# State-space stretch of a transformer block: where angles, sines, low parts, input products and modulation sums are made

**Profile.** The page is one execution under the profiler, slowest core; times in us unless marked ns, Lnnn a source line. Parts: engine busy times, 40 slices in busy tenths (PEclk is TensorE's granted clock), DMA queues, the critical chain, the costliest instruction groups (busy, mean ns, idle before and its releaser), DMA issues.

```text
span 4070.5 us, 73504 instructions
## 1 busy us (share of the span) xinstructions
PE 3896.7 (96%) x30344; PEld 3623.0 (89%) x30344; DVE 2419.1 (59%) x3404; ACT 1675.2 (41%) x2349; POOL 804.2 (20%) x595
## 2 busy tenths in 40 slices
PE   6999999899999988999999999999999999989997
PEld 6777678899999978999999999999899997778887
DVE  5999977643677677555555555543333333657556
ACT  4223345644355576333344334432222223243674
POOL 4878764044300000000000000000000002213223
PEclk9999999999999999999999999999999999999999
DMA  5877774354455544555555455532523223214323
GB/s 213 307 302 281 300 278 142 123 195 166 176 186 186 186 132 146 186 185 186 215 216 206 176 206 185 186 124 94 166 101 103 103 85 130 97 63 145 114 105 134
DMA packets 142741, 695.06 MB, mean 171 GB/s; under 512 B 44384, under 2 KB 54752, under 8 KB 62816
## 3 DMA queue, kind: packets, MB, share of 16 engines
q1 hardware_dynamic: 89952, 641.77, 43.7%
q10 hardware_dynamic: 52608, 50.74, 3.8%
HBM read 672.54 MB, written 19.92 MB: 170 GB/s over the span
## 4 chain that ended last, share of the span: by engine, by line
PE 78%; DVE 14%; issue 3%; ACT 3%; DMA 1%; POOL 1%; ACTq 0%; DVEq 0%; SPq 0%; POOLq 0%
PE banks L422 50%; PE banks L2250 17%; DVE w_lo L400 2%; DVE pq L1356 1%; DVE banks L1346 1%; PE banks L2161 1%; PE banks L2318 1%; PE banks L2421 1%; DVE banks L1333 1%; PE banks L2487 1%; PE banks L2462 1%; DVE rq L1392 1%; ACT gw L739 1%; PE banks L2337 1%; DMA heads_d<-stg 1%
## 5 line engine op out<-in xcount | busy, mean ns | idle before, releaser
L422 PE MATMUL banks<-h_hi,w_hi 128*128 128x256 f32 (+1 forms) x6176 | 1651.6, 289 | 53.6 <-DVE w_lo L400 15.7
L422 PE MATMUL banks<-h_hi,w_lo 128*128 128x256 f32 (+1 forms) x6176 | 1627.7, 285 | 0.0
L422 PE MATMUL banks<-h_lo,w_hi 128*128 128x256 f32 (+1 forms) x6176 | 1627.4, 285 | 0.0
L392 ACT CAST w_hi<-ring 128x1024 fp32r<-128x1024 f32 x986 | 985.6, 1049 | 1061.6 <-PE banks L2250 454.1
L400 DVE TENSOR_TENSOR w_lo<-ring,w_hi 128x1024 fp32r<-128x1024 f32 x810 | 1007.3, 1276 | 538.9 <-ACT w_hi L392 535.3
L422 PEld LDWEIGHTS banks<-h_hi,w_hi 128*128 128x128 f32 x6176 | 1117.0, 190 | 114.7 <-issue 85.2
L422 PEld LDWEIGHTS banks<-h_hi,w_lo 128*128 128x128 f32 x6176 | 1112.4, 190 | 13.2 <-issue 0.5
L422 PEld LDWEIGHTS banks<-h_lo,w_hi 128*128 128x128 f32 x6176 | 1109.8, 189 | 11.7
L400 POOL TENSOR_TENSOR w_lo<-ring,w_hi 128x1024 fp32r<-128x1024 f32 x176 | 445.5, 2535 | 1620.3 <-ACT w_hi L392 1618.7
L2250 PE MATMUL banks<-wp_hi,w_hi 128*128 128x256 f32 x2048 | 576.4, 281 | 5.4 <-DVE wp_lo L1629 5.1
L2250 PE MATMUL banks<-wp_hi,w_lo 128*128 128x256 f32 x2048 | 576.1, 281 | 0.0
(11 more groups left out here) (388 smaller groups left out, 4316.7 us busy)
## 6 DMA issues: line engine op xcount, KB each, us to landing
ring<-in_stream_dram SPq DMA_DIRECT2D x555, 1024.0 KB, 4.8
spare<-in_stream_dram SPq DMA_DIRECT2D x30, 1024.0 KB, 5.7
cst<-in_stream_dram SPq DMA_DIRECT2D x23, 1024.0 KB, 5.8
g_in<-g_out ACTq DMA_DIRECT2D x8, 1024.0 KB, 6.7
g_out<-stage ACTq DMA_DIRECT2D x31, 256.0 KB, 2.6
heads_d<-stg ACTq DMA_DIRECT2D x4, 1024.0 KB, 8.8
hb<-heads_d ACTq DMA_DIRECT2D x8, 512.0 KB, 3.9
X<-in_x_in_dram SPq DMA_DIRECT2D x2, 1024.0 KB, 7.2
```

Source lines behind the costliest of these rows:

```text
L392: act.copy(w_hi[:, t.par, s], weights(t.slot)[:, s]).then_inc(hi_done, 1)
L422: m = pe.matmul(bank(b, e - a, a), w[:, t.par, k], x(k)[:, a:e], start=first and a == 0, stop=last and e == n, skip_group_check=e - a < n)
```

**Old kernel.**

| what | before |
|---|---|
| time, three runs | 4033.06, 4033.31, 4020.36 us (median 4033.06) |
| profiled execution | span 4070.5 us (its own time is not among the three) |
| busy over the span | PE 96%, DVE 59%, ACT 41%, POOL 20% |
| stretch of the 64 units | about 100 to 586 us of the span |
| PE there, by line: union of busy time | dense L422 235.0, modulation L2061 115.1, input products L2035 70.9, output L2081 60.8, turns L2069 23.3 us |
| phases on DVE (L1255 to L1263), 120 to 590 us | 58.6 us for 7 groups of 8 units, 8.4 each |
| output coefficients on DVE (L1277 to L1284) | 38.1 us for 7, 5.4 each |
| GpSimd, rotation ops (L1112, L1113, L1115) | 101.4 + 86.2 + 89.8 us for 60 units |
| ScalarE waiting for a weight tile, 100 to 600 us | 100.4 + 37.1 + 20.9 us |
| SyncE waiting for TensorE before a load, 100 to 590 us | 218.0 + 213.3 us |

**Task.**

```python
# state-space part: 64 groups of 16 channels, 64 complex states each, both directions
lam_bar = jnp.exp(lam * step)
bu = jnp.einsum('bsgc,gnc->bsgn', u, b_bar)                 # input products
_, states = lax.associative_scan(_ssm_combine, (a, bu), reverse=reverse, axis=1)
y = jnp.real(jnp.einsum('bsgn,gcn->bsgc', states, c_mat))
# modulation of the later layers: two vectors (c, c_ctx) against 2 x 2048 x 6144 weights
shift, scale, gate = jnp.split(s_lat @ w_mod[layer] + b_mod[layer], 3, axis=-1)
shift_c, scale_c, gate_c = jnp.split(s_ctx @ w_mod[layer] + b_mod[layer], 3, axis=-1)
```

**Modification.**

1. **Angles and sines.** VectorE tabulates 16 + 16 phases for a unit instead of sines. GpSimd adds them to the 256 phases and takes off the whole turns (three operations for a unit instead of six). ScalarE makes sine and cosine from these (Abs, Sin, Sin for each unit, three units ahead). `rot` has four buffers instead of three.
2. **Low parts.** In the stretch GpSimd makes both halves of every low part; VectorE makes none.
3. **Phases and coefficients** on VectorE take 4 and 5 operations instead of 10 and 8.
4. **Input products** of two units are issued together, alternating between them, and their buffers are waited for in pairs.
5. **Modulation sums** stay in one PSUM bank: the stationary vectors stand in a window of zeros that moves, so that each of 16 batches adds into its own two rows of four groups of 32. It is read out twice instead of 24 times, and turned once at the end, in the first gate tile, instead of 24 times in between.

```diff
 @@ ScalarE
-            def tables(c0):
-                act.wait_ge(S("phs_ready"), c0 + 1)
-                act.activation(tab[c0 % 2][:], ph[:, 0:2], ACT.Sin, scale=TURN).then_inc(S("tab_ready"), 1)
+            def rotate(u):
+                act.wait_ge(S("xph_ready"), u + 1)
+                if u >= 4:
+                    act.wait_ge(S("pq_ready"), u - 3)
+                x = xph[:, u % 2]
+                act.activation(aph[:, u % 2], x, ACT.Abs).then_inc(S("abs_ready"), 1)
+                act.activation(rot[:, u % 4, 1], x, ACT.Sin, scale=TURN)
+                act.wait_ge(S("abs_ready"), u + 1)
+                act.activation(rot[:, u % 4, 0], aph[:, u % 2], ACT.Sin, bias=V("halfpi"), scale=-TURN)\
+                    .then_inc(S("rot_ready"), 1)
...
-                hi_split(act, dense_slot(c0, 2))
-                mix_out(c0, 0)
-                hi_split(act, dense_slot(c0, 3))
-                mod_out(3 * c0)
-                mix_out(c0, 2)
...
+                for v in range(8):
+                    if v in (0, 1, 3, 4, 6):
+                        hi_split(act, mix_low(c0, v))
+                    if 8 * c0 + v + 3 < UNITS:
+                        rotate(8 * c0 + v + 3)
+                    if c0 == 5 and v == 1:
+                        mod_out(0)
+                    if v == 3 and c0:
+                        gelu(c0 - 1)
+                    if v in (0, 2, 3, 5, 6):
+                        mix_out(c0, v)
+            mod_out(1)
 @@ GpSimd
-            def rotation(u):
...
+            def phase(u):
...
+                if u >= 2:
+                    pool.wait_ge(S("rot_ready"), u - 1)
+                ta, tb = tab[c0 % 2][:, v, 0:16], tab[c0 % 2][:, v, 16:32]
+                pool.tensor_tensor(rt[:, 0], ta.unsqueeze(2).to_broadcast([P, 16, 16]),
+                                   tb.unsqueeze(1).to_broadcast([P, 16, 16]), ALU.add).then_inc(S("rt_ready"), 1)
+                pool.wait_ge(S("rt_ready"), 2 * u + 1)
+                pool.tensor_scalar(rt[:, 1], rt[:, 0], MAGIC, MAGIC, ALU.add, ALU.subtract).then_inc(S("rt_ready"), 1)
+                pool.wait_ge(S("rt_ready"), 2 * u + 2)
+                pool.tensor_tensor(xph[:, u % 2], rt[:, 0], rt[:, 1], ALU.subtract).then_inc(S("xph_ready"), 1)
...
                 if v in (0, 1, 3, 4, 6):
-                    lo_split(pool, mix_low(c0, v), 0)
+                    for h_ in (1, 0):
+                        lo_split(pool, mix_low(c0, v), h_)
                 if u + 3 < UNITS:
-                    rotation(u + 3)
+                    phase(u + 3)
 @@ VectorE, unit loop (phases and coefficients shortened as well)
-                if v in (0, 1, 3, 4, 6):
-                    lo_split(dve, mix_low(c0, v), 1)
 @@ TensorE
-            def bu(u):
+            def bu_pair(u):
...
                 if u >= 2:
-                    pe.wait_ge(S("bu_free"), u - 1)
+                    pe.wait_ge(S("bu_free"), u)
                 d, j = v // 4, v % 4
                 for f in range(2):
-                    m = pe.matmul(bank(4 + u % 2, T, f * T), b_st[s_, c0 % 2, d, f], qku[s_, 20 + c0],
-                                  start=True, stop=True)
-                m.then_inc(S("bu_done"), 1)
+                    for w in range(2):
+                        s_ = slice(32 * (j + w), 32 * (j + w) + 32)
+                        m = pe.matmul(bank(4 + (u + w) % 2, T, f * T), b_st[s_, c0 % 2, d, f], qku[s_, 20 + c0],
+                                      start=True, stop=True)
+                        if f:
+                            m.then_inc(S("bu_done"), 1)
...
-                if q % 4 == 0 and q:
-                    pe.wait_ge(S("mod_out"), q // 4)
+                if q == 64:
+                    pe.wait_ge(S("mod_out"), 1)
                 pe.wait_ge(tile_loaded[t.slot], t.loaded())
+                a = 30 - 2 * (q // 4 % 16)
                 for j in range(4):
-                    m = pe.matmul(banks[32 * j:32 * j + 32, 7, :], csp[:, 4 * (q % 4) + j], weights(t.slot)[:, 4 * j:4 * j + 4],
-                                  start=(q % 4 == 0), stop=(q % 4 == 3))
+                    m = pe.matmul(banks[32 * j:32 * j + 32, 7, :], csp[:, 4 * (q % 4) + j, a:a + 32], weights(t.slot)[:, 4 * j:4 * j + 4],
+                                  start=(q % 64 == 0), stop=(q in (63, 95)))
...
-                if v in (0, 2, 5) and q:
-                    pe.wait_ge(S("mix_read"), d)
-                    mod_turn(q // 4 - 1)
-                if u + 2 < UNITS:
-                    bu(u + 2)
                 if u and u % 2 == 0:
                     ssm_out(u - 2)
+                if u % 2 == 0 and u + 2 < UNITS:
+                    bu_pair(u + 2)
```

More of the change, by code:

```diff
@@ L242, in build @@
         c_st = place("c_st", [P, 2, 8, 32], F32, Dd + 14 * K)
-        rot = place("rot", [P, 3, 2, 16, 16], F32, Dd + 80 * K)
-        ph = place("ph", [P, 3, 8, 32], F32, Dd + 86 * K)
-        tab0 = place("tab0", [P, 2, 8, 32], F32, Dd + 89 * K)
+        rot = place("rot", [P, 4, 2, 16, 16], F32, Dd + 128 * K)
+        modrows = place("modrows", [P, 2, 512], F32, Dd + 136 * K)
+        pick = place("pick", [P, 32], F32, Dd + 140 * K)
+        xph = place("xph", [P, 2, 16, 16], F32, Dd + 80 * K)
+        aph = place("aph", [P, 2, 16, 16], F32, Dd + 82 * K)
+        ph = place("ph", [P, 4, 8, 32], F32, Dd + 84 * K)
+        tab0 = place("tab0", [P, 8, 32], F32, Dd + 89 * K)
         us2 = place("us2", [P, T], F32, Dd + 91 * K)
@@ L248, in build @@
         td = place("td", [P, 2, T], F32, TA + 8 * K)
-        tab1 = place("tab1", [P, 2, 8, 32], F32, TA + 14 * K)
+        tab1 = place("tab1", [P, 8, 32], F32, TA + 14 * K)
         tab = [tab0, tab1]
@@ L324, in build @@
         q1 = place("q1", [P, HEADS, T], F32, Dd + 112 * K)
-        csp = place("csp", [P, KC, 32], F32, Dd)
-        mtmp = place("mtmp", [P, 512], F32, Dd + 2 * K)
+        csp = place("csp", [P, KC, 62], F32, Dd)
         modf = mods[:].rearrange("p l m s -> p (l m s)")
@@ L552, in _, with mod_out @@
                     act.activation(s5w[:, 6:8], s5w[:, 4:6], ACT.Sin, scale=TURN).then_inc(S("s5_act"), 1)
-                if j == 6:
-                    tables(0)
             for j in range(4):
                 hi_split(act, Tile("v", j).next())
[L558 to L563, removed]
+                if j < 3:
+                    rotate(j)
+            def mod_out(r):
+                act.wait_ge(mm_done, (Tile("mix", MIX * 5 + mix_at(1, 1)), Tile("mix", MIX * 7 + mix_at(7, 1)))[r].done())
+                act.copy(modrows[:, r], bank(7)).then_inc(S("mod_out"), 1)
             def mix_out(c0, v):
@@ L586, in _, with mods_read @@
                     act.dma_start(c_st[:], ssm_c[c0 + 1]).then_inc(S("c_loaded"), 16)
-                hi_split(act, dense_slot(c0, 2))
-                mix_out(c0, 0)
-                hi_split(act, dense_slot(c0, 3))
-                mod_out(3 * c0)
-                mix_out(c0, 2)
[L592 to L610, removed]
+                for v in range(8):
[10 more added lines that the diff above has]
+            mod_out(1)
             act.dma_start(cst[:, _iota:], consts[:, _iota:]).then_inc(S("back"), 16)
+            def mods_read():
+                act.wait_ge(S("mod_turned"), 1)
+                act.copy(modf, bank(7, 192)).then_inc(S("mod_read"), 1)
             def squares(g):
@@ L634, in _ @@
                     act.wait_ge(S("pq_ready"), UNITS)
+                if j == 2:
+                    mods_read()
                 if j == 1:
@@ L1104, in rotation @@
                     pool.wait_ge(S("tab_ready"), c0 + 1)
[L1105 to L1116, removed]
+                if u:
+                    pool.wait_ge(S("xph_ready"), u)
+                if u >= 2:
[7 more added lines that the diff above has]
+                pool.tensor_tensor(xph[:, u % 2], rt[:, 0], rt[:, 1], ALU.subtract).then_inc(S("xph_ready"), 1)
             for j in range(4):
@@ L1120, in _ @@
                 if j < 3:
-                    rotation(j)
+                    phase(j)
+            pool.wait_ge(lo_done[1], N0["mix"] + 1)
             for u in range(UNITS):
@@ L1243, in _ @@
             TABV = V("tab", 0, 32)
-            def cols(a, c0):
-                return a[:, 8 * c0:8 * c0 + 8].unsqueeze(2).to_broadcast([P, 8, 32])
             def phases_dve(c0):
[L1251 to L1267, removed]
+                tb = TABV.unsqueeze(1).unsqueeze(1).to_broadcast([P, 2, 8, 32])
+                fr = small[:, 128:256].rearrange("p (f u) -> p f u", f=2)[:, :, 8 * c0:8 * c0 + 8]
+                L(dve.tensor_tensor(ph[:, 0:2], fr.unsqueeze(3).to_broadcast([P, 2, 8, 32]), tb, ALU.mult))
+                L(dve.tensor_scalar(ph[:, 2], ph[:, 0], MAGIC, MAGIC, ALU.add, ALU.subtract))
+                L(dve.tensor_tensor(ph[:, 0], ph[:, 0], ph[:, 2], ALU.subtract))
+                dve.tensor_tensor(tab[c0 % 2][:], ph[:, 0], ph[:, 1], ALU.add).then_inc(S("tab_ready"), 1)
             def coeffs_dve(c0):
@@ L1274, in coeffs_dve @@
```

(53 more changed lines are left out.)

**Outcome.** Run time went up by 0.68%.

The changed kernel takes 4051.96 us (median of 5 runs, 4043.11 to 4070.55) against 4025.15 us before (5 runs, 4020.36 to 4033.31): a ratio of 1.0068, 95% interval [1.0045, 1.0091]. It is slower, by about 27 us.

A forecast was written before the change was run, and what follows sets the result against it. VectorE and TensorE filled 60 us a group; TensorE would set the new pace at about 51 us, held to 53 to 56 by the stream. Eight groups save about 45 us: likeliest 3988 us, range 3962 to 4018.

The forecast's parts named there:

- the step from loads to pace: Stretch of 64 units: from summed engine loads per group, TensorE sets the pace at about 51 us, 7 to 8 less.
- The table loads: ScalarE in the stretch: sigmoids for gates switch tables at 1.28 us a load, putting ScalarE near 40 us before waits.
- The way to the other side: ScalarE's single queue and GpSimd's 4.8 us low parts: dense tiles wait 1.5 us each, clock falls, about 4045 us; slower 0.07.
- Two rivals: Experiments' theories B (GpSimd too slow with both halves) and C (paired input-product waits hold TensorE and VectorE); no chances given.
- TensorE's bound of about 51 us a group: TensorE in the stretch: three turns fewer save about 4 us, paired input products 3 to 4, leaving about 51 a group.
- The pairing: TensorE's input products, 1.13 us a unit alone: pairing may save 3 to 4 us a group if two units' products overlap.
- The fear that the stream would cap a group at 53 to 56 us: Weight stream: 51 us a group needs about 350 GB/s, share 0.93, with fewer buffers; ScalarE's tile waits would reach TensorE.
- VectorE's phases and coefficients: VectorE in the stretch: loses about 8 us a group of this work, beside 11.9 us of low parts; some 40 remain.
- The 2.4 us that the prediction read for a low part by two engines: Low parts in the stretch: two engines took 2.4 us for one; GpSimd alone would take 4.8.

**Why the prediction was wrong.**

The forecast was 3988 us, between 3962 and 4018; 4052 us came, and in the other direction.

**What failed is the step from loads to pace.** The prediction summed what each engine would hold in a group of 8 units (VectorE 40 us, GpSimd 42, ScalarE 40, TensorE 51), concluded "So TensorE sets the new pace", and never asked in which order two engines with in-order queues hand work to each other. The change makes ScalarE depend on GpSimd for the first time in this loop: its sines need GpSimd's phases. GpSimd makes the phases of a unit behind the low part of the tile that ScalarE has just cast, and ScalarE's next cast stands behind the sines. So neither runs ahead of the other: cast 1.0 us until the first half is done, low part 4.8, phases 2.6, sines and the copy 1.4. In the trace of the changed kernel that is 9.7 us for each of five units and 2.7 for each of three; with gelu and its table loads 59.6 us, and the groups measured 60 to 63. The old bound of 61 us, VectorE's and TensorE's load, was taken away and a chain of the same length put in its place.

**The main cause is this order.** With nothing changed but GpSimd's phases moved ahead of its low part the kernel took 3980.3 us, 72 us less than the changed kernel and a ratio of 0.9882 [0.9833, 0.9931] to the one before; a group fell to 51.6 us on average, and in one window of 60 us TensorE was busy 59.6 us at a granted clock of 1.00. Every other part of the change was still in it.

**The table loads were counted as load, not as part of a chain.** The prediction put them into ScalarE's 40 us and moved on, as ScalarE had room. In the chain most of each 1.28 us adds to the time: groups 4 to 6 took 66 to 70 us, and with the sigmoids moved out of the stretch, 24 loads or 31 us fewer in these three groups, they took 57 to 63, 25 us less together, and the kernel 4030.5 us. This is why the change lost time instead of only failing to gain.

**The way to the other side was nearly named.** The prediction said that ScalarE "holds casts, sines, table loads and waits for tiles in one queue" and gave 4045 us, but it expected TensorE to wait for low parts and ScalarE for tiles. TensorE waited only 12 us for low parts in the changed kernel, and ScalarE 9 us for tiles. The wait that ended last was VectorE's for sines, 135 us, and behind it TensorE's for VectorE.

**Two rivals fell.** GpSimd was not too slow by its work: with VectorE taking half of the low parts back the kernel took 4022.2 us, no faster than before, since the chain was still closed, 11.1 us instead of 12.4 over two units. And the paired wait for the input products was not the hold: issued alone they cut the wait of TensorE's weight loads for VectorE's buffers from 47 to 12 us, and the time was 4050.0 us.

**What was right.** TensorE's bound of about 51 us a group held once the phases stood first: 51.6 on average. The pairing fits two units' products into the 1.13 us of one: over the stretch the input products filled 70.9 us of TensorE before and 36.1 with the phases first, 4.4 us a group less where 3 to 4 were taken. The fear that the stream would cap a group at 53 to 56 us did not come true there: it ran at 363 GB/s and a share of 0.92 in the best 60 us.

**Wrong in size** were VectorE's phases and coefficients: from 13.8 us a group the prediction took 8 off, and 12.8 were left (39.3 and 50.0 us over seven groups), though there are half as many operations; with the phases first 7.0 were left. In the changed kernel VectorE had this time to spare, as it waited 135 us for sines. The 2.4 us that the prediction read for a low part by two engines, and 2.39 for VectorE's half, are means that mix two kinds; the last section shows them.

**What to carry to other kernels.**

When a change moves a step from one engine to another, write down for each engine the order of its program and draw who waits for whom within one period; a closed loop through two in-order queues has a period of its own, the sum of the latencies in it, and no engine's busy share shows it. The sign in a profile is that no engine is full and two engines each wait for the other. Put the short work that others wait for ahead of the long work that nobody needs yet: here that order was worth 72 us, and giving half of the low parts back to VectorE 30. A cost inside such a loop, like a table load, adds to the time although its engine has idle time: here 25 of 31 us.

**What the hardware showed unexpectedly.**

VectorE's phase operations got slower although they got fewer. In the changed kernel the last two of a group, on 256 elements a row, took 2.17 and 2.45 us on average, though the quickest of either line took 0.42. The timeline of VectorE shows one such pair:

```profile
252.67 2.45 DVE L1255 TENSOR_TENSOR ph<-ph 128x256 f32<-128x256 f32 x1
255.16 2.44 DVE L1256 TENSOR_TENSOR tab<-ph 128x256 f32<-128x256 f32 x1
```

GpSimd ran the two halves of a low part from 252.48 to 257.32. Each of VectorE's two operations lasts as long as one of those halves. Both engines read two tensors of SBUF in them. The Trainium skill, "SBUF — State Buffer", section "SBUF: two separate sides", says that such an operation of VectorE and one of GpSimd share a pair of ports under an exclusive lock, and that the loser waits for the whole instruction; this trace agrees, with 2.45 us against 0.42. With GpSimd's phases moved ahead of its low part fewer of VectorE's operations met a half: the same two took 0.82 and 1.06 us on average.

In the kernel before the same shows in VectorE's half of a low part. The mean of 2.39 us mixes halves of 1.22 us, while GpSimd was at no half, and of 2.8 to 3.4, beside GpSimd's half (timelines of both engines):

```profile
207.91 1.22 DVE L400 TENSOR_TENSOR w_lo<-ring,w_hi 128x1024 fp32r<-128x1024 f32 x1
217.05 2.37 POOL L400 TENSOR_TENSOR w_lo<-cst,w_hi 128x1024 fp32r<-128x1024 f32 x1
217.60 2.90 DVE L400 TENSOR_TENSOR w_lo<-cst,w_hi 128x1024 fp32r<-128x1024 f32 x1
```

VectorE's half, started second, ends 1.1 us after GpSimd's, so the two together took 3.45 us and not 2.4. With the low part shared again in the changed kernel all but one of VectorE's halves started ahead of GpSimd's or with it and they took 1.22 to 1.23 us each; it was GpSimd's half that then took up to 3.46.

Around a short wait of TensorE more was lost than the wait. In the kernel before it waited 0.95 us for a low part until 331.64 us. The granted clock was 1.00 in the 3.6 us ahead of that, 0.53 from 331.6 to 335.1 us, nearly all of it at the lower level of 1.2 GHz, and 1.00 again behind; a matmul of the dense product took 0.41 us at the lower level and 0.28 at the higher. In the three windows of the changed kernel shown above, where TensorE stood idle for 6, 13 and 16 of 60 us, the granted clock was 0.94, 0.91 and 0.89; with the phases moved ahead it was 1.00 in two windows with under 1 us of idle time.
